# ScalarE modulates half of the channels ahead of the experts, memory norm and one conditioning step change place around the routing

**Profile.** How to read it: one execution, slowest core, us unless ns; L and a number is a source line. 1 busy time by engine, 2 the same in 40 slices (tenths; PEclk the granted TensorE clock), 3 DMA queues, 4 the chain that set the end, 5 groups by cost and what they waited for, 6 DMA issues and landing times.

```text
span 3481.9 us, 41332 instructions
## 1 busy us (share of the span) xinstructions
PE 2983.3 (86%) x16192; PEld 2491.7 (72%) x16192; DVE 2193.8 (63%) x3324; ACT 1530.6 (44%) x2153; POOL 133.6 (4%) x175
## 2 busy tenths in 40 slices
PE   7888989999867779998599997889936788997898
PEld 6666667877656667776488986779913377996897
DVE  2233077878763478888746655547679925775575
ACT  0111036667532257777445557445510024553554
POOL 1000000000000000000000000000025400000000
PEclk9999989999988889999799998999967889998999
DMA  8443448888742267778444551435501133554353
GB/s 272 147 147 121 151 163 297 295 296 308 253 169 85 87 224 281 290 286 296 149 150 168 196 176 61 144 113 180 189 30 37 61 139 121 184 179 145 123 186 109
DMA packets 373490, 610.31 MB, mean 175 GB/s; under 512 B 9616, under 2 KB 232864, under 8 KB 373168
## 3 DMA queue, kind: packets, MB, share of 16 engines
q1 hardware_dynamic: 367328, 585.14, 47.8%
q0 software_dynamic: 5968, 22.53, 1.8%
HBM read 606.58 MB, written 1.05 MB: 175 GB/s over the span
## 4 chain that ended last, share of the span: by engine, by line
PE 69%; DVE 22%; issue 4%; ACT 3%; DMA 2%; POOL 0%; DVEq 0%; SPq 0%; ACTq 0%; POOLq 0%
PE bank L575 15%; PE bank L572 14%; PE bank L574 14%; PE bank L573 14%; DVE parts L1975 6%; DVE ARENA L1988 5%; PE bank L643 5%; DVE ARENA_R L2000 2%; PE bank L863 2%; PE bank L580 1%; PE bank L898 1%; PE bank L899 1%; DVE ARENA L2000 1%; ACT ARENA L1447 1%; PE bank L964 1%
## 5 line engine op out<-in xcount | busy, mean ns | idle before, releaser
L1975 DVE TENSOR_TENSOR parts<-ring,parts 128x1024 fp32r<-128x1024 f32 x896 | 1047.5, 1219 | 306.5 <-ACT parts L1439 305.8
L1439 ACT CAST parts<-ring 128x1024 fp32r<-128x1024 f32 x896 | 889.8, 1046 | 171.2 <-PE bank L574 107.0
L572 PE MATMUL bank<-ARENA_R,parts 128*128 128x256 f32 x2112 | 601.0, 285 | 48.9 <-DVE ARENA_R L2000 24.4
L573 PE MATMUL bank<-ARENA_R,parts 128*128 128x256 f32 x2112 | 598.9, 284 | 0.0
L574 PE MATMUL bank<-ARENA_R,parts 128*128 128x256 f32 x2112 | 598.2, 283 | 0.0
L572 PE MATMUL bank<-parts,ARENA_R 128*128 128x512 f32 x1184 | 474.6, 401 | 24.6 <-DVE parts L1975 14.7
L573 PE MATMUL bank<-parts,ARENA_R 128*128 128x512 f32 x1184 | 469.3, 396 | 0.0
L574 PE MATMUL bank<-parts,ARENA_R 128*128 128x512 f32 x1184 | 469.3, 396 | 0.0
L572 PEld LDWEIGHTS bank<-ARENA_R,parts 128*128 128x128 f32 x2112 | 407.2, 193 | 54.4 <-DVE ARENA_R L2000 27.3
L573 PEld LDWEIGHTS bank<-ARENA_R,parts 128*128 128x128 f32 x2112 | 406.9, 193 | 1.8
L574 PEld LDWEIGHTS bank<-ARENA_R,parts 128*128 128x128 f32 x2112 | 406.5, 192 | 0.0
(11 more groups left out here) (168 smaller groups left out, 3333.4 us busy)
## 6 DMA issues: line engine op xcount, KB each, us to landing
ring<-in_ffn_w_up SPq DMA_DIRECT2D x88, 1024.0 KB, 5.1
ring<-in_moe_w_gate SPq DMA_DIRECT2D x76, 1024.0 KB, 5.7
ring<-in_moe_w_up SPq DMA_DIRECT2D x76, 1024.0 KB, 7.2
ring<-in_moe_w_down SPq DMA_DIRECT2D x76, 1024.0 KB, 5.1
ring<-in_w_ada SPq DMA_DIRECT2D x56, 1024.0 KB, 5.1
ring<-in_ffn_w_down SPq DMA_DIRECT2D x44, 1024.0 KB, 4.9
ring<-in_xa_wkv SPq DMA_DIRECT2D x32, 1024.0 KB, 5.6
ring<-in_a_w_in SPq DMA_DIRECT2D x16, 1024.0 KB, 5.5
```

What stands on the lines that cost most here:

```text
L572: eng.matmul(o, l.hi, r.hi, start=start, stop=False)
L573: eng.matmul(o, l.hi, r.lo, start=False, stop=False)
L1439: eng.copy(parts_of(n, i)[0], halves_of(in_ring(n), n)[i]).then_inc(hi.sem, 1)
L1975: eng.tensor_tensor(low, halves_of(in_ring(n), n)[i], high.bitcast(F32), ALU.subtract) \
```

**Old kernel.**

| what | value |
|---|---|
| median of 3 runs | 3483.18 us (3481.54 to 3484.25) |
| profiled execution | 3483.74 us, span 3481.9 us |
| TensorE busy | 2983.3 us (86%) |
| VectorE busy | 2193.8 us (63%) |
| ScalarE busy | 1530.6 us (44%) |
| chain that ended last | TensorE 69%, VectorE 22%, issue 4%, ScalarE 3%, DMA 2% |
| four conditioning steps ahead of the first routing | 13.98 us on TensorE, from 446.11 |
| TensorE busy, 560 to 800 us (first loop over experts) | 230.26 of 240 us, granted clock 0.99 |
| TensorE busy, 1275 to 1300 us (second loop, its beginning) | 24.66 of 25 us, granted clock 1.00 |
| granted clock of TensorE, 1230 to 1245 us (second routing) | 0.50 |

**Task.**

```python
cond = jax.nn.silu(c) @ w_ada + b_ada
...
x = layer_norm(DEEPNORM_ALPHA * x + gate[:, None, :] * y, ln_g[layer, 0], ln_b[layer, 0])
shift, scale, gate = mods[:, layer, 1, 0], mods[:, layer, 1, 1], 1.0 + mods[:, layer, 1, 2]
h = x * (1 + scale[:, None, :]) + shift[:, None, :]          # modulate
probs = jax.nn.softmax((h @ w_router).astype(jnp.float32), axis=-1)   # route: best group, then 2 of its experts
...
y = moe_ffn(h, ...)      # (silu(h @ w_gate[e]) * (h @ w_up[e])) @ w_down[e], weighted and summed
...
mem_n = mem * lax.rsqrt(jnp.mean(mem * mem, -1) + EPS)   # rms_norm of the memory, before its gain; second block
```

**Modification.** ScalarE scales and shifts channels 512 to 1023 with eight ACTIVATEs on 128 columns each, straight from the transposes' banks; VectorE keeps channels 0 to 511. One of the four conditioning steps ahead of each routing goes into the loop over units. ScalarE has an Exp on a spare column ahead of its modulation. In the second expert stage the memory's squares and roots are ScalarE's first work of the stage, the scaling follows VectorE's half of the modulation, and the memory's transposes and copies stand after the transposes of H back to tokens. The scratch tile of the squares moves to the arena's start. GpSimd's stream, with the load of the memory, is as before.

```diff
--- before.py
+++ after.py
@@ -362,7 +362,7 @@
             v.HIDS = a.take(4, 2, 64, at=a.at, whole=ARENA_R)
             v.HID = a.take2(4, P)
             v.H = a.take(KD, T, at=a.at)
-            v.junk = a.take(D, at=a.at)
+            v.junk = a.take(D, at=0)
             v.Y = a.take2(D)
             v.S = a.take(TT, 2 * P, whole=ARENA_R)
             v.ST = [a.take(T, whole=ARENA_R) for _ in range(3)]
@@ -633,7 +633,7 @@
                         pe.wait_ge(vector.sem, vector.at(*key, "rows", t, k))
                         b = next_bank(*key, t, k)
                         transposes(b, [(j * P, src[:, t, (k + j) * P:(k + j + 1) * P]) for j in range(4)], *key, t, k)
-                        frees(b, counter, *key, t, k)
+                        frees(b, counter[k // 4] if isinstance(counter, tuple) else counter, *key, t, k)
 
             def ada_step(v, h, b=None):
                 w = whole(take(("ada", v, h), cols_of(A["w_ada"], v * D + h * 256, 256), False))
@@ -814,12 +814,13 @@
 
 
                 key = ("moe", layer)
-                ada_more(4)
-                channels(X, vector, *key)
+                ada_more(3)
+                channels(X, (vector, scalar), *key)
                 pe.wait_ge(landed["wr"], 16)
                 b = next_bank(*key, "router")
                 for t in range(TT):
-                    pe.wait_ge(vector.sem, vector.at(*key, "modulated", t, 4))
+                    pe.wait_ge(vector.sem, vector.at(*key, "modulated", t, 0))
+                    pe.wait_ge(scalar.sem, scalar.at(*key, t, 4))
                     for k in range(KD):
                         last = mm(banks[b][:, t * NE:(t + 1) * NE], MO.H[:, k, t * P:(t + 1) * P], WR[:, k, :],
                                   k == 0, k == KD - 1)
@@ -831,6 +832,8 @@
                         transposes(b, [(j * P, MO.H[:, k + j, t * P:(t + 1) * P]) for j in range(4)],
                                    *key, "back", t, k)
                         frees(b, vector, *key, "back", t, k)
+                if layer == 1:
+                    channels(MO.mem, scalar, "mem")
                 before, ones = const("past0")[:, 0:P], const("ones")
                 pe.wait_ge(vector.sem, vector.at(*key, "mask"))
                 b = next_bank(*key, "places")
@@ -974,13 +977,11 @@
                 for u in range(-1, NU):
                     if u + 1 < NU:
                         up("gate", u + 1)
-                    if u < 0 and layer == 1:
-                        channels(MO.mem, scalar, "mem")
                     if u >= 0:
                         turn(u)
                     if u >= 1:
                         scatter(u - 1)
-                    if layer == 0 and 0 <= u < 12:
+                    if 0 <= u < (13 if layer == 0 else 1):
                         ada_more(b=pool_bank())
                     g, ks, last_turn = gather_turns(u)
                     gather(g, ks)
@@ -1578,7 +1579,18 @@
             def moe(layer):
                 key = ("moe", layer)
                 fence(*(("mlstm",) if layer == 0 else ("moba",)))
-                ada_more(4)
+                ada_more(3)
+                if layer == 1:
+                    sc.wait_ge(landed["mem"], 16)
+                    rms_scalar(MO.mem, lambda t: MO.junk, "mem")
+                act(STAT[:, 41:42], STAT[:, 40:41], ACT.Exp)
+                shift, scale = 48 * layer + 24, 48 * layer + 32
+                for t in range(TT):
+                    sc.wait_ge(sums.sem, sums.at(*key, t, 4))
+                    for k in range(4, KD):
+                        act(MO.H[:, k, t * P:(t + 1) * P], banks[bank_of(*key, t, 4)][:, (k - 4) * P:(k - 3) * P],
+                            ACT.Identity, scale=MOD[:, scale + k:scale + k + 1], bias=MOD[:, shift + k:shift + k + 1])
+                    scalar.named(*key, t, 4)
                 sc.wait_ge(vector.sem, vector.at(*key, "logits"))
                 act(MO.pr, MO.pr, ACT.Exp, *key, "exp")
                 for t in range(TT):
@@ -1586,6 +1598,13 @@
                         sc.wait_ge(sums.sem, sums.at(*key, "back", t, k))
                         split_high(MO.HR[:, t, k * P:(k + 4) * P], banks[bank_of(*key, "back", t, k)][:, :],
                                    *key, "back", t, k)
+
+                if layer == 1:
+                    for t in range(TT):
+                        for k in range(0, KD, 4):
+                            sc.wait_ge(sums.sem, sums.at("mem", t, k))
+                            copy(MEMN[:, k:k + 4, t * P:(t + 1) * P],
+                                 banks[bank_of("mem", t, k)][:, :].rearrange("p (a b) -> p a b", a=4), "mem", t, k)
 
                 def gather(g, ks):
                     for k in ks[::2]:
@@ -1611,14 +1630,6 @@
                             act(sil, o[:, :], ACT.Silu, *key, "gate", u + 1)
                         else:
                             copy(sil, o[64:P, :], *key, "gate_low", u + 1)
-                    if u < 0 and layer == 1:
-                        sc.wait_ge(landed["mem"], 16)
-                        rms_scalar(MO.mem, lambda t: MO.junk, "mem")
-                        for t in range(TT):
-                            for k in range(0, KD, 4):
-                                sc.wait_ge(sums.sem, sums.at("mem", t, k))
-                                copy(MEMN[:, k:k + 4, t * P:(t + 1) * P],
-                                     banks[bank_of("mem", t, k)][:, :].rearrange("p (a b) -> p a b", a=4), "mem", t, k)
                     if u >= 0:
                         n = UNITS[u][3]
                         turned = banks[bank_of(*key, "turned", u)][:, 0:256 * n].rearrange("p (k s) -> p k s", k=4)
@@ -2266,13 +2277,16 @@
                 key = ("moe", layer)
                 v = 6 * layer + 3
                 fence(*(("mlstm",) if layer == 0 else ("moba",)))
-                ada_more(4)
+                ada_more(3)
                 for t in range(TT):
-                    for k in range(0, KD, 4):
-                        ve.wait_ge(sums.sem, sums.at(*key, t, k))
-                        add = modulated(t, k, v + 1, v, MO.H, *key)
-                        vector.named(*key, t, k)
-                        add(*key, "modulated", t, k)
+                    ve.wait_ge(sums.sem, sums.at(*key, t, 0))
+                    add = modulated(t, 0, v + 1, v, MO.H, *key)
+                    vector.named(*key, t, 0)
+                    add(*key, "modulated", t, 0)
+                if layer == 1:
+                    ve.wait_ge(landed["mem"], 16)
+                    for t in range(TT):
+                        rms(t, MO.mem, MO.mem, None, "mem")
                 vector.named(*key, "h")
                 pr, sel, w1, w2, c2 = MO.pr, MO.sel, MO.w1, MO.w2, MO.c2
                 pairs, gs, gm = MO.pairs, MO.gs, MO.gm
@@ -2386,10 +2400,6 @@
                             low_ahead((*key, "gate", u + 1, j))
                     if g is not None and u + 1 == FIRST[g - 1]:
                         one_hot(g)
-                    if u < 0 and layer == 1:
-                        ve.wait_ge(landed["mem"], 16)
-                        for t in range(TT):
-                            rms(t, MO.mem, MO.mem, None, "mem")
                     if u + 1 < NU and UNITS[u + 1][3] == 1:
                         sil = MO.SIL[(u + 1) % 2][0:64, :]
                         ve.wait_ge(scalar.sem, scalar.at(*key, "gate_low", u + 1))
```

**After the run.** Run time stayed within half a per cent, up by 0.32%.

The changed kernel takes 3495.3 us (median of 7 runs, 3493.85 to 3501.51) against 3484.25 for the kernel before in the same comparison: a ratio of 1.0032, 95% interval 1.0023 to 1.0041, so it is about 11 us slower. The forecast was 3487.5 us, between 3479 and 3495. The execution that was profiled took 3501.51 us, the longest of the seven; its late differences are therefore not put down to the change without a second trace. In both stages the residual ahead of the routing begins some 0.5 us later than in the trace before; that is taken off in what follows.

The account below looks back on a forecast made before the run. Around each routing the chain of hops VectorE-TensorE-ScalarE bounds, no engine being full; in the loops TensorE does. First routing net -3.8 us, second +8.9, together +5.1, a little less for saved table loads: 3487.5 us, between 3479 and 3495.

Parts of the forecast that it names:

- ScalarE waits for the memory: Second routing: memory lands 7.6 us after issue, so the first router half starts at about 1231.4 instead of 1223.10, +8.3 us.
- The table load of the exponential: Exp's table load moves ahead of the wait: 1.28 us off the first routing, 1.3 given back at the second.
- The memory's transposes wait for banks: Second routing: transposes need banks VectorE frees only after choosing, and stand before the places product: about +3.6 us.
- What the loop's first step gives back: Step ahead of second stage's first unit loses 4.36 us waiting, 3.68 transposes; TensorE waits some 3 for one-hot: -5.2 us.
- The first routing's gain: First routing: less conditioning, shared modulation, hidden table load, faster router half sum to -7.3 us; net -3.8 with the moved step.
- The moved step in the second loop: Conditioning step moved from ahead of the second routing into the second stage's loop adds 3.5 us.
- The path to a faster kernel: Memory lands before ScalarE needs it, or its wait is hidden; second routing gains like the first: about 3474 us.
- saved table loads: ScalarE's saved table loads make the total a little less than +5.1 us.

**Why the kernel became slower, and where the forecast went wrong.**

**The main cause.** In the second expert stage ScalarE's first work is the memory's norm, ahead of its half of the modulation. The memory's load is issued only when the layer norm before is written, at 1218.31 us, and lands 8.4 us later; ScalarE waited 13.28 us, TensorE 14.25 us for ScalarE, and the router product started at 1233.57 us instead of 1223.10. All that follows, the choice of experts, their ranking and so the loading of their weights, hung behind it. With the memory's norm put back into the loop and all else of the change kept, the kernel took 3481.45 us; with the norm where the change has it but the memory loaded during the attention, 3483.69; with the change as it is, 3495.3. So the wait for one late load is worth 11.6 us, as much as the whole loss; the change's other losses and gains about cancel. The length of the norm itself, ahead of the modulation, is a smaller part: with the memory loaded early the router product still started 3.0 us later, counted from the end of the attention, than with the norm back in the loop.

**ScalarE waits for the memory: forecast right, a little small.** The forecast put the first router half at 1231.4 us. It came at 1233.57, of which 0.5 is a later start of the stage; the landing was 8.4 us after the issue where 7.6 had been read, and eight ACTIVATEs on 128 columns took 3.95 us, so four took about 2.0, where the forecast had put 1.4 without a row for them. The table load of the exponential left the path at the first routing; at the second it stands behind the wait for the memory, on ScalarE's way to the modulation, as the forecast had counted it. At the first, between VectorE's subtraction of the maximum and ScalarE's exponential lay 0.04 us instead of 1.5 (which held the 1.28 us load). The Trainium skill, "ScalarE: Activation LUTs", section "What ACT_TABLE_LOAD costs", gives about 1283 ns for the load and as much again, about 1380 ns, for a drain at every switch of sets: the load agrees with the 1.28 us here, the drain isn't seen, since in the kernel before the exponential began 0.02 us behind the load's end, and a load behind busy work (at 496.11 us in the kernel after) began 0.02 us behind the cast ahead of it.

**The memory's transposes wait for banks: forecast right.** They take the four banks that VectorE frees only with its splits behind the mask, and the places product stands behind them. The forecast was 3.6 us; the product began 4.2 us after the first of those splits instead of 0.8, and with the transposes moved behind it the kernel took 3491.56 us, 3.7 less. That 3.6 and 3.7 agree so well is in part luck: behind the transposes the product ran in 1.19 us, ahead of them in 2.28, so in the trace only 2.2 us of the delay had reached the gather; where the rest of the 3.7 lies was not followed.

**What the loop's first step gives back: right.** The memory's norm no longer stands between the gate and the up product of the first unit. Forecast 5.2 us, seen 5.9: the second stage was 11.7 us behind at its gather and 5.8 at the second unit.

**The first routing's gain was forecast right and its fate wrong.** The forecast took 7.3 us off the routing, of which 6.4 came, and let all of it reach the end, less 3.5 for the moved step on a TensorE-bound loop. By the traces none of it reached the end; with the first stage's part of the change alone the kernel took 3484.1 us against 3485.1, a difference within the noise. The failed step is that a loop whose TensorE is 96% busy passes on every microsecond. Two places in it are set by VectorE, the second of them behind ScalarE's casts, which waited 3.91 us for up weights, and there TensorE waited, lost its clock and gave back 3.6 us. The timeline of the kernel after, two gathers of the first loop:

```profile
500.19 3.40 PE L866 MATMUL bank<-ARENA_R 128*128 128x256 f32 x16 [3.02 <-DVE ARENA_R L1999]
...
594.49 2.08 PE L866 MATMUL bank<-ARENA_R 128*128 128x256 f32 x8 [3.73 <-DVE SCR L2013]
```

The same two in the timeline of the kernel before:

```profile
506.23 2.35 PE L863 MATMUL bank<-ARENA_R 128*128 128x256 f32 x16 [0.22 <-DVE ARENA_R L1988]
...
599.49 1.22 PE L863 MATMUL bank<-ARENA_R 128*128 128x256 f32 x8 [1.23 <-DVE SCR L2002]
```

TensorE came to the first gather sooner but had to wait 3.02 us for VectorE's one-hot, which stands behind eight low parts; the gather then took 3.40 us instead of 2.35 (granted clock 0.50 from 501.5 to 503.4), and of a lead of 6.0 us 4.7 were left. At the second it waited 3.73 us for a conditioning drain instead of 1.23. Busy times by stretch (PE, PEld, DVE, ACT, POOL; then granted clock, DMA share, GB/s) behind that wait, first after, then before:

```profile
594.50:597.00 2.50, 2.50 (x10) 2.40 (x11) 1.38 (x4) 0.74 (x2) 0.00 (x0) 0.50 1.02 392
597.00:600.00 3.00, 3.00 (x9) 2.33 (x9) 0.45 (x2) 1.11 (x2) 0.00 (x0) 0.56 1.08 368
```

```profile
599.50:602.00 2.50, 2.50 (x15) 2.24 (x16) 1.83 (x5) 1.01 (x3) 0.00 (x0) 1.00 0.92 321
```

Half the clock (1.2 GHz) behind the longer wait, full clock (2.4 GHz) behind the shorter one: a lead of 5.0 us shrank to 2.7. The Trainium skill, "TensorE: Matmul & The Clock Gate", section "What's actually happening", says that TensorE's clock is gated by how busy it has lately been, at 1.2 GHz when idle and 2.4 when warm; the trace agrees with the two levels. The added step then cost its own length, as forecast: TensorE came to it 2.6 us ahead, ran its 3.62 us of matmuls, and was 0.8 us behind at the next unit's transposes (833.26 instead of 832.42). The 0.8 was gone again at the end of the loop.

**The moved step in the second loop was priced at half.** The forecast added 3.5 us, its length on TensorE, and that much appeared at once (the lag went from 5.8 to 9.3 us over that unit). But with this step alone put ahead of the routing again the kernel took 3488.33 us, 7.0 less. The step also shifts the turn in which later gathers take three shared banks, and that is the other half, which the forecast had put at nothing: near the end of that loop five units took 107.9 to 108.2 us in the four traces with the shifted turn and 104.8 in the four with the old one, the kernel that has the step in the loop but the old turn among them. That kernel was no faster all the same (3495.19 us): in its one trace the end of the first loop took 118.8 us with the old turn where 115.3 had been taken with the shifted one, and the stretch around the step in the second loop 35.5 instead of 33.2. Why the first loop does better with the shifted turn and the second with the old one stays open.

**The path to a faster kernel was overrated.** The forecast said that a hidden wait for the memory would give about 3474 us. With the memory loaded early it was 3483.69: the bank wait and the moved step in the second loop remained, and the first stage's gain had never reached the end.

Of the 7.8 us between forecast (3487.5) and measurement (3495.3), about 2.8 lie in the first stage (3.8 forecast as gain, 1.0 measured), 3.5 in the second loop's step (7.0 instead of 3.5) and 1.1 in the starting value (3483.18 instead of 3484.25 us for the kernel before). The rest of the second stage, with the wait for the memory in it, was forecast at +5.4 and comes out of the runs at about +4.4 (3488.33 us with the step ahead of the routing against 3484.88, and 1.0 gained in the first stage). No run shows the 0.8 us that the forecast took off for saved table loads.

**What to carry to other kernels.**

Before work is put at the head of an engine's stream, look up when its data land, not only when the engine is idle: ScalarE had been idle for 17.2 us ahead of the exponential at that routing, but the memory landed only 12 us into them, and everything behind it in program order waited. A gain ahead of a loop reaches the end only if no other engine and no queue sets a point in that loop; look for the first gather or cast that waits for something else, because there the lead becomes idle time, and idle time can cost TensorE its clock as well. A product moved into a loop is priced with its bank's place in a shared turn, not by its length alone. And a delay is read on the engine that sets the pace: a late operation of ScalarE that stands behind casts waiting for weights says nothing yet of TensorE.

**What the runs showed of the hardware.**

Two waits of 3.02 and 3.73 us were each followed by matmuls at half clock (gather of 16: 3.40 us instead of 2.35; of 8: 2.08 instead of 1.22), so part of the lead was lost: of 6.0 us 4.7 were left behind the first, of 5.0 us 2.7 behind the second. The trace with the first stage's part alone shows both waits again (3.01 and 3.53 us). The eight ACTIVATEs on 128 columns from the banks cost 3.95 us, 0.49 each, where VectorE's four operations on 512 columns did the other half in about 2.9 us (0.69 each): ScalarE's half was the slower one.
